# First and last expert pair in contraction halves, the next router's weights fetched inside the loop, one PSUM bank renumbered

### What does this kernel compute?

```python
for l in range(DEPTH):                       # DEPTH = 2
    mix = even_mixer(x, ...) if l % 2 == 0 else odd_mixer(x, ...)
    x = layer_norm(ALPHA * x + mix, ln_g[l, 0], ln_b[l, 0])
    xa = memory_cross_attn(x, mem, wq_x[l], wk_x[l], wv_x[l], wo_x[l])
    x = layer_norm(ALPHA * x + xa, ln_g[l, 1], ln_b[l, 1])
    ff = hierarchical_moe(x, wr_group[l], br_group[l], wr_expert[l], br_expert[l], w1[l], w3[l], w2[l])
    x = layer_norm(ALPHA * x + ff, ln_g[l, 2], ln_b[l, 2])

def expert_block(args):                      # for every expert e and its tokens
    xblk, e = args
    hid = jax.nn.silu(xblk @ w1[e]) * (xblk @ w3[e])     # 1024 -> 512
    return hid @ w2[e]                                   # 512 -> 1024
```

### What does the change do?

Three edits.

**Halves.** In pairs 0 and 15 of each layer a tile no longer holds one matrix, but half the contraction of two: tile 0 the first half (k 0 to 3) of w1 and w3 of expert a, tile 1 the second half; tiles 2 and 3 the same of b; tile 4 the first half of both experts' w2, tile 5 the second. Each of these tiles is loaded by two DMAs of 1024 KB instead of one of 2048 KB. TensorE waits for the second tile only in the middle of H, and for the second group of X only there. After the first half it signals `mid_filled`, on which the first tile's slot is free. Y runs the first half of both output halves, then the second half of both, and takes both banks at its start. The other 14 pairs are as before.

**Router.** The loads of the next layer's router weights and biases stand behind the gather of pair 3, inside the loop, instead of before the gather of pair 0.

**Banks.** The tail's first value piece keeps its bank, the second takes the one after it.

```diff
+HALVED = (0, PAIRS - 1)
+MID_FILLS = 3
@@ schedule
+            tail_bank = turn[0] + 2 * TT - MT
             for m in range(MT):
-                job_at((turn[0] + 2 * TT - MT) % BANKS, "v", 1, 1, m)
+                job_at((tail_bank + m) % BANKS, "v", 1, 1, m)
                 xt_jobs(3 * l + 3, ((0,), (1, 2, 3))[m])
@@ place_tiles
-            landed[slot] += 16
-            release[slot] = ("filled", (("H", l, p, 0), ("H", l, p, 1), ("Y", l, p, 1))[j // 2])
+            landed[slot] += 32 if p in HALVED else 16
+            if p in HALVED and j % 2 == 0:
+                release[slot] = ("mid", MID_FILLS * (len(HALVED) * l + HALVED.index(p)) + j // 2 + 1)
+            else:
+                release[slot] = ("filled", (("H", l, p, 0), ("H", l, p, 1), ("Y", l, p, 1))[j // 2])
@@ SyncE
+            def load_halves(l, place_, j, a, b, signal):
+                for n, (w, e, k) in enumerate((((w1, a, 8), (w3, a, 8)), ((w1, b, 8), (w3, b, 8)),
+                                               ((w2, a, 4), (w2, b, 4)))[j // 2]):
+                    rows_of = w[l, bass.ds(e, 1)].rearrange("o (p k) n -> p (o k n)", k=k)
+                    sp.dma_start(place_[:, n * 2048:(n + 1) * 2048],
+                                 rows_of[:, j % 2 * 2048:(j % 2 + 1) * 2048]).then_inc(signal, 16)
@@ TensorE, hidden
-                for r in range(2):
-                    at_.wait_drained(pe, "X", p, r)
+                at_.wait_drained(pe, "X", p, 0)
+                if at_.ahead or p not in HALVED:
+                    at_.wait_drained(pe, "X", p, 1)
                 dst = take(at_, "H", p, b)
+                if not at_.ahead and p in HALVED:
+                    for k in range(KD):
+                        if k % 4 == 0:
+                            at_.wait_drained(pe, "X", p, k // 4)
+                            w = tile_of(2 * b + k // 4)
+                        for half in range(2):
+                            mm = pe.matmul(dst[half * SLOTS:(half + 1) * SLOTS, :], xgt[:, k, b * SLOTS:(b + 1) * SLOTS],
+                                           w[:, half * 2048 + k % 4 * HID:half * 2048 + (k % 4 + 1) * HID],
+                                           start=(k == 0), stop=(k == KD - 1))
+                        if k == 3:
+                            mm.then_inc(mid_filled, 1)
+                    mm.then_inc(*at_.fills("H", p, b))
+                    return
@@ TensorE, expert_out
+                if not at_.ahead and p in HALVED:
+                    dsts = [take(at_, "Y", p, h) for h in range(2)]
+                    for part in range(2):
+                        w = tile_of(4 + part)
+                        for h in range(2):
+                            for q in range(2):
+                                for b in range(2):
+                                    at_col = b * 2048 + q * D + h * HALF
+                                    mm = pe.matmul(dsts[h][b * SLOTS:(b + 1) * SLOTS, :], hidt[b][:, 2 * part + q, :],
+                                                   w[:, at_col:at_col + HALF],
+                                                   start=(part == 0 and q == 0), stop=(part == 1 and q == 1))
+                            if part:
+                                mm.then_inc(*at_.fills("Y", p, h))
+                        if part == 0:
+                            mm.then_inc(mid_filled, 1)
+                    return
@@ GpSimd, experts
                     gather(l, xg[p % 2], from_row[:, p:p + 1], gathered[p % 2])
+                    if p == ROUTER_PAIR and l + 1 < DEPTH:
+                        load_router(l + 1)
+                        load_biases(l + 1)
@@ GpSimd, the layers
                 dispatch(l)
-                if l + 1 < DEPTH:
-                    load_router(l + 1)
-                    load_biases(l + 1)
                 experts(l)
```

More of the change, by code:

```diff
@@ L59 @@
 ROUTE_FIRST, ROUTE_AT = (0, 1), (3, 0)
-V_PAIR, V_SLOT = 6, 2
+V_PAIR, V_SLOT, ROUTER_PAIR = 6, 2, 3
+HALVED = (0, PAIRS - 1)
+MID_FILLS = 3
 def schedule():
@@ L489, in trunk @@
         landed = [sem(f"slot_landed{n}") for n in range(RING + 2)]
+        mid_filled = sem("mid_filled")
         filled = [sem(f"bank_filled{n}") for n in range(BANKS)]
@@ L613, in wait_free @@
                     wait_filled(sp, *free[1])
+                elif free and free[0] == "mid":
+                    sp.wait_ge(mid_filled, free[1])
                 elif free:
@@ L646, in _ @@
                     p, j = name[2:]
-                    load_moe(l, moe_view(slot), j, 2 * p, 2 * p + 1, landed[slot])
+                    (load_halves if p in HALVED else load_moe)(l, moe_view(slot), j, 2 * p, 2 * p + 1, landed[slot])
                 else:
```

### Where does the old version spend its time?

The page is one execution under the profiler, slowest core; times in us unless marked ns, Lnnn a source line. Parts: engine busy times, 40 slices in busy tenths (PEclk is TensorE's granted clock), DMA queues, the critical chain, the costliest instruction groups (busy, mean ns, idle before and its releaser), DMA issues.

```text
span 1749.0 us, 17711 instructions
## 1 busy us (share of the span) xinstructions
PE 1588.2 (91%) x7312; PEld 944.9 (54%) x7312; DVE 686.9 (39%) x1065; ACT 340.6 (19%) x530; POOL 88.2 (5%) x118
## 2 busy tenths in 40 slices
PE   7999999979999999899879998999599998999994
PEld 5879877854434434343358877867333443343432
DVE  4666344422332323223544267145423332233336
ACT  3224341111111111111121222240011111111110
POOL 3000000110000000000000001001000000000000
PEclk9999999889999999999999999999599999999997
DMA  8324411759999999999632222115599999999992
GB/s 281 113 73 169 145 49 49 284 164 426 426 427 422 425 425 428 426 427 427 270 120 97 96 96 74 47 74 205 213 415 427 426 427 426 427 426 427 427 426 84
DMA packets 67761, 490.45 MB, mean 280 GB/s; under 512 B 6992, under 2 KB 7072, under 8 KB 43104
## 3 DMA queue, kind: packets, MB, share of 16 engines
q1 hardware_dynamic: 59248, 468.73, 65.4%
q0 software_dynamic: 8432, 20.55, 3.4%
HBM read 491.35 MB, written 6.29 MB: 285 GB/s over the span
## 4 chain that ended last, share of the span: by engine, by line
PE 65%; DMA 27%; DVE 5%; issue 2%; ACT 1%; SPq 1%; POOL 0%; DVEq 0%; POOLq 0%
PE ps L698 29%; DMA ring<-in_w_dram 21%; PE ps L977 17%; PE ps L1001 6%; DMA area_x<-in_w_dram 4%; PE ps L859 2%; PE ps L882 2%; PE ps L740 2%; PE ps L1014 1%; PE ps L793 1%; PE ps L1015 1%; PE ps L960 1%; DVE xs L1394 1%; PE ps L801 1%; DVE stats L1340 1%
## 5 line engine op out<-in xcount | busy, mean ns | idle before, releaser
L977 PE MATMUL ps<-ring,area_b 128*64 128x512 f32 x1648 | 462.5, 604 | 40.0 <-DMA ring<-in_w_dram 27.5
L977 PEld LDWEIGHTS ps<-ring,area_b 128*64 128x64 f32 x1648 | 152.4, 139 | 263.6 <-issue 261.4
L1676 DVE TENSOR_TENSOR area_a<-area_a,ps 64x512 f32<-64x512 f32 x64 | 69.3, 1082 | 456.9 <-ACT area_a L1241 456.9
L1001 PE MATMUL ps<-ring,area_a 128*64 128x512 f32 x816 | 228.2, 599 | 1.0 <-ACT area_a L1245 0.6
L1374 DVE TENSOR_TENSOR w_lo<-ring,w_hi 128x2048 fp32r<-128x2048 f32 x50 | 112.4, 2288 | 119.7 <-ACT w_hi L1133 119.6
L1696 DVE TENSOR_TENSOR xs<-xs,ps 128x512 f32<-128x512 f32 x240 | 151.1, 682 | 20.2 <-PE ps L1015 18.5
L1241 ACT ACTIVATE area_a<-ps 64x512 f32<-64x512 f32 x64 | 37.9, 592 | 534.5 <-PE ps L977 534.5
L1001 PEld LDWEIGHTS ps<-ring,area_a 128*64 128x64 f32 x816 | 70.5, 138 | 110.3 <-issue 109.6
L1683 DVE SCALAR_TENSOR_TENSOR y_lo<-ps,gate_of,y_hi 128x512 fp32r<-128x512 f32 x64 | 48.0, 750 | 205.0 <-ACT y_hi L1250 205.0
L977 PE MATMUL ps<-area_x,area_b 128*64 128x512 f32 x272 | 121.8, 601 | 4.6 <-DMA ring<-in_w_dram 4.6
L1133 ACT ACTIVATE w_hi<-ring 128x2048 fp32r<-128x2048 f32 x50 | 93.1, 1913 | 115.2 <-PE ps L698 107.4
(11 more groups left out here) (211 smaller groups left out, 1793.4 us busy)
## 6 DMA issues: line engine op xcount, KB each, us to landing
ring<-in_w_dram SPq DMA_DIRECT2D x154, 2048.0 KB, 23.5
area_x<-in_w_dram SPq DMA_DIRECT2D x26, 2048.0 KB, 25.1
area_kv<-in_w_dram SPq DMA_DIRECT2D x12, 2048.0 KB, 25.9
ring<-in_w_in_odd_dram SPq DMA_DIRECT2D x6, 2048.0 KB, 8.1
ring<-in_wk_x_dram SPq DMA_DIRECT2D x4, 2048.0 KB, 7.8
ring<-in_wv_x_dram SPq DMA_DIRECT2D x4, 2048.0 KB, 8.1
ring<-in_wq_x_dram SPq DMA_DIRECT2D x4, 2048.0 KB, 7.8
ring<-in_wo_x_dram SPq DMA_DIRECT2D x4, 2048.0 KB, 8.1
```

Source lines behind the costliest of these rows:

```text
L977: mm = pe.matmul(dst[half * SLOTS:(half + 1) * SLOTS, :], xgt[:, k, b * SLOTS:(b + 1) * SLOTS], w[half][:, k * HID:(k + 1) * HID], start=( ...
L1001: mm = pe.matmul(dst[b * SLOTS:(b + 1) * SLOTS, :], hidt[b][:, q, :], w[b][:, q * D + h * HALF:q * D + (h + 1) * HALF], start=(q == 0), st ...
L1676: dve.tensor_tensor(hid[b].rearrange("s (q p) -> s p q", q=4), silu_sb.rearrange("s (p q) -> s p q", q=4), ps[SLOTS:P, H_BANKS[b], :].rear ...
```

### What were the times without the change?

| | |
|---|---|
| median of three timed runs | 1751.1 us |
| the profiled execution | 1751.14 us |
| its span | 1749.0 us |
| TensorE busy | 1588.2 us (91%) |
| VectorE busy | 686.9 us (39%) |
| ScalarE busy | 340.6 us (19%) |
| GpSimd busy | 88.2 us (5%) |
| moved by DMA | 490.45 MB, mean 280 GB/s |
| mean granted clock of TensorE | 0.963 |

### What did the forecast say?

The prediction took the full DMA queue at 427 GB/s to bound the expert stages after each restart. Gains of 15.5 + 3.5 + 10.1 + 4.0 + 3.5 = 36.6 us gave 1714.5 us, range 1708 to 1726.

### Did it help?

Faster: a run takes 1.8% less time than it did.

The changed kernel takes 1718.46 us (median of 4 runs, 1717.31 to 1719.41), the kernel before 1750.96 us beside it (1746.88 to 1751.11, 4 runs). The ratio is 0.982, with a 95% interval of 0.9803 to 0.9837: 32.5 us faster. Forecast were 1714.5 us, a gain of 36.6, and a range of 1708 to 1726.

A forecast was written before the change was run, and what follows sets the result against it.

The forecast's parts named there:

- TensorE's start and the first slot in layer 0: Front of layer 0's experts: X transposes start 9.1 us earlier, clock stays high, first slot free 16.9 us earlier; 15.5 net.
- Is the earlier restart carried to the end?: Layer 0's experts: slots freed one by one just keep pace with a queue wanting one every 4.91 us.
- The router's fetch: Moved into layer 0's saturated expert loop: costs 0.7 us, bounds 0.4 and 2.2, since a full queue covers most latency.
- rival (b): Expert fronts give less, through small holes or a 2.2 us fetch: only 10 and 2 us remain, 1722; 13%.
- The stage ends: End of each layer's experts: halved last hidden product leaves 3.5 us after its last tile, so Y ends 3.5 us earlier.
- rival (a): Both stage ends: the last tile ends the stage, so they give nothing, 1721.5; against it a 0.8 us margin; 12%.
- What costs nothing: Pairs 0 and 15, both layers: 24 tiles become 48 DMAs, free because SP issues tiles 20 to 30 us before landing.
- rival (d): Last pairs: each of 12 extra pieces costs a third of 3.2 us in the queue, 13 us more, 1727; 5%.
- (e): Halved pairs: added pieces don't overlap, 12 at 3.2 us cost 38.4 us; slower at 1753 to 1772; 2%.
- The tail: Second value piece in another bank follows the first transposes without waiting: 10.1 us gained, bounds 7 and 10.2.
- rival (c): Tail runs into VectorE: x_lo late by 3 us, 1717.5; against it 1.4 us to spare; 5%.
- Layer 1's front: Start of layer 1's experts: first slot free at 1260.3 instead of 1264.60; 4.0 us gained, bounds 2.0 and 5.5.

### Why was the prediction right or wrong?

The time lay inside the range. The bank and the earlier start of TensorE worked by the mechanisms given for them; the fetch's price, the stage ends and the start of layer 1 did not come out as reasoned, and the range was wide enough for their sum. The gain was 32.0 us of span instead of 36.6. By its own steps:

- **TensorE's start and the first slot in layer 0: right.** X starts 9.3 us earlier relative to the key piece, the clock stays up, and the first issue moved by 17.2 us (forecast 16.9).
- **"Is the earlier restart carried to the end?": right.** With the fetch out of the way 16.8 of 17.2 us arrive at the last landing. The 0.7 us taken off for the third gather was not lost.
- **The router's fetch, 0.7 us with an upper bound of 2.2: wrong, and the largest miss.** It costs 3.6 us. The bound came from the DMA engines' busy share in an otherwise empty queue, taken as the most that the same transfers could hold up. In the full queue they hold up more, so rival (b) was right about the fetch and wrong that the earlier restart would then be lost. A landing view of the changed kernel shows one of these 32 KB transfers taking 11.2 us, where in the gap of the kernel before its kind took 2.9:

```profile
wr<-in_wr_expert_dram POOLq DMA_DIRECT2D x1, 32.0 KB, 11.2
```

  Why 0.15 MB cost as much as 1.5 MB of weights is open: no run varied the number or the size of the small transfers. It also escaped the sign that the prediction had set for it: in layer 0 the DMA share shows no hole in pair 1, only GB/s fall and a tile lands 7.5 us behind the one before. Together with the gather, layer 0's front is 13.2 and not 15.5.
- **The stage ends, 3.5 us each: mis-sized, 3.0 and 2.8.** The step that failed is "its first half runs on the third tile, landed one tile earlier". TensorE is not there when that tile lands: behind the unhalved pair 14 it still has Y, the first hidden product and the return to tokens to do, 26.95 us of work in a pair of 29.4. From the second hidden product of pair 14 it gained 46.8 - 44.4 = 2.4 us, which is that slack and no more. So the second hidden product ends 4.5 us behind the landing of its last piece (830.1 against 825.6), not the forecast 3.5. Pair 14 halved moved the wait back to the tile. By the last landing the gain reads as 3.0, since the halved tiles themselves land half a us later (6 x 0.08). The margin for the last tile, which rival (a) rested on, held.
- **"What costs nothing": wrong by 1 us.** The pieces cost 0.08 us a tile in the full queue, so the direction of rival (d) is real, at less than a tenth of the price given to it, and (e) is out. Halved tiles land 4.99 us apart on average, just inside the 5 us set as a sign of being wrong.
- **The tail: right, 10.3 instead of 10.1 from the first transposes on.** The bank was the only wait, and the bank alone gave 10.0. The other 1.0 us of the table's 11.3 lies ahead of the transposes and is not the bank's: mostly, the first value piece ran at the lower clock for a shorter time, 8.80 us instead of 9.54. Timeline of the kernel before:

```profile
865.57 9.54 PE L801 MATMUL ps<-ring,area_e 128*128 128x512 f32 x16 [4.63 <-issue]
```

  VectorE was in time by 0.6 us, not by the 1.4 that spoke against rival (c).
- **Layer 1's front, 4.0 us: too much.** The first slot does come free 3.8 us earlier (9.0 us behind the X transposes, not 12.8), but the stretch shrank by 3.2, and without pair 0's halves by only 1.3 to 1.6 less than that. The stretch also varies where nothing was changed for it: 459.3 us with the bank alone and 461.1 with the router's fetch alone, against 462.2. Over all traces with pair 1 whole, the six with pair 0's slots released in the middle have 458.3 to 460.4 us (mean 459.0) and the four with pair 0 whole 459.3 to 462.2 (mean 460.7), so about 2 us is what can be said. The second small hole is about as deep, as forecast: DMA share 0.88 in 1255 to 1260 us, where the kernel before has 0.92 in 1285 to 1290. What the forecast passed over is that TensorE starts no earlier here: of each two slots of pair 0 the first comes 3.6 to 3.9 us earlier, the second only 0.6 to 0.8. Y of pair 0 ends 33.6 us behind the X transposes, where it was 33.8, with part of it at the lower clock and a wait of 0.6 us in both. Timelines of the changed kernel and of the kernel before:

```profile
1250.60 8.78 PE L1035 MATMUL ps<-ring,area_a 128*64 128x512 f32 x32 [0.62 <-ACT area_a L1292]
...
1276.95 8.62 PE L1001 MATMUL ps<-ring,area_a 128*64 128x512 f32 x32 [0.61 <-ACT area_a L1245]
```

  That part of the early restart runs into the late second slots is argued from this, not shown. How much of the loss is this and how much chance is open.
- 1.3 us of the difference is the start of the kernel, which no edit touches.

### What carries over to other kernels?

In a stage that a full DMA queue bounds, count from the moment when the queue restarts: what starts the compute engine earlier, and with it the release of every slot, arrives almost whole at the end, 16.8 of 17.2 us here (a gather issued ahead of unrelated loads, with a finer release on top). A first slot freed earlier by itself brings less: 2.8 of 3.4 us in layer 0 and roughly half of 3.4 to 3.8 in layer 1. At the stage's other end a finer grain gives no more than the compute engine has to spare in one step, so read that slack first. Put small transfers where the queue is idle: their price in a gap did not bound their price in a full one here, and do not let a value wait for a PSUM bank that the step just before it fills, when another is free.

### What did the runs show of the hardware?

- Seven small loads from GpSimd (0.15 MB) in a queue full of 2 MB tiles lengthened the stream by 3.6 us at pair 3 and by 1.7 us at pair 1, where part of them falls into the gap; alone they kept the engines busy for 2.2 us. While they were under way the DMA share stayed at 1.03 and the rate fell from about 420 to 309 GB/s: the busy share does not show such a loss.
- Weight tiles moved as two DMAs of 1024 KB instead of one of 2048 KB stream at 420 GB/s against 427, at the same busy share of 1.01.
- TensorE's clock stayed at the higher level (a hidden product 7.09 us) when 8 transposes followed a busy stretch directly, and was at the lower one (9.89 us) after 9.15 us without work.
